# Softmax's division moved to the gate's rows, and the last stage's PSUM banks dealt out anew

## The diff under test

- Softmax's division: the probabilities stay unnormalised. The gate stays in rows (gate_rows, one query on each partition), and its 128 columns of a head are multiplied by 1/total (the new stage "scale"). The matmul that transposes them is now part of the head's probability-value step, into free columns 256 to 384 of the same bank; VectorE multiplies the product by it from PSUM. The turns of the gate's blocks are gone.
- ScalarE, not VectorE, copies half of the product out of PSUM (pv_sum).
- From block GB0 on, projections alternate between banks 0 and 1. Bank 3 becomes a second turn bank (from the turn of kb on), so a turn waits for the read of the last but one; bank 2 takes the product of every second head from head 9 on.

```diff
+LATE_RING, PV_BANK_2, TURN_BANK_2 = 2, 2, 3
 for _b in BLOCKS:
-    _banks = [(_ring + i) % RING for i in range(_n)]
+    _late = BLOCKS.index(_b) >= BLOCKS.index("GB0")
+    if _b == "GB0":
+        EARLY_READ, _ring = dict(_last), 0
+    _banks = [(_ring + i) % (LATE_RING if _late else RING) for i in range(_n)]
...
-B_STAGES = {"scores": 0, "least": 1, "exp": 2, "norm": 3, "pv": 10, "pv_sum": 11, "y_hi": 13, "y_lo": 14}
+B_STAGES = {"scores": 0, "least": 1, "exp": 2, "norm": 3, "scale": 8, "pv": 10, "pv_sum": 11, "y_hi": 13, "y_lo": 14}
...
-            if what[0] in "QG":
+            if what[0] == "Q":
...
+def second_bank(n):
+    return n >= FIRST_LATE_TURN and (n - FIRST_LATE_TURN) % 2 == 1
...
             def turn_tiles(step, tiles):
                 n = TURNS.index(step)
-                if n:
+                if n == 0:
+                    pe.wait_ge(first_read, 6)
+                elif n <= FIRST_LATE_TURN:
                     pe.wait_ge(turn_read, n)
                 else:
-                    pe.wait_ge(first_read, 6)
+                    pe.wait_ge(turn_read, n - 1)
...
                 elif what == "turn":
-                    pe.wait_ge(norm_ok, h + 1)
+                    pe.wait_ge(exp_ok, h + 1)
...
                     # pv, on TensorE
-                    if h:
+                    pe.wait_ge(scaled, h + 1)
+                    if h > H_A:
+                        pe.wait_ge(y_ok, h - 1)
+                    elif h:
                         pe.wait_ge(y_ok, h)
+                    pv_ps = pv_of(h)
+                    nc.tensor.transpose(pv_ps[:, 2 * P:3 * P], gate_rows[:, bass.ts(h % H_A, P)], ident[:])
...
+                elif what == "pv_sum":      # on ScalarE
+                    act.wait_ge(pv_ok, h + 1)
+                    if h > H_A:
+                        act.wait_ge(yb_lo, h - H_A)
+                    elif h:
+                        act.wait_ge(y_ok, h)
+                    nc.scalar.copy(pv_sum[:], pv_ps[:, P:2 * P]).then_inc(half_ok, 1)
...
             def norm(h):
                 dve.wait_ge(exp_ok, h + 1)
-                ch.link(nc.vector.reciprocal(inv[:], total[:]))
-                w = tiles_of(h) * P
-                nc.vector.tensor_scalar(prob_of(h)[:, 0:w], prob_of(h)[:, 0:w], inv[:], None, ALU.mult).then_inc(norm_ok, 1)
+                if h:
+                    dve.wait_ge(scaled, h)
+                nc.vector.reciprocal(inv[:], total[:]).then_inc(norm_ok, 1)
+
+            def scale(h):
+                dve.wait_ge(norm_ok, h + 1)
+                dve.wait_ge(gated, GATES.index(g_block(h)) + 1)
+                at = bass.ts(h % H_A, P)
+                nc.vector.tensor_scalar(gate_rows[:, at], gate_rows[:, at], inv[:], None, ALU.mult).then_inc(scaled, 1)
 
             def pv(h):
-                dve.wait_ge(pv_ok, h + 1)
-                ch.link(nc.vector.tensor_copy(pv_sum[:], pv_ps[:, P:2 * P]))
+                dve.wait_ge(half_ok, h + 1)
                 ch.link(nc.vector.tensor_tensor(pv_sum[:], pv_ps[:, 0:P], pv_sum[:], ALU.add))
-                dve.wait_ge(turn_read, turn_no("block_turn", g_block(h)) + 1)
-                at = bass.ts(h % H_A, P)
-                y = pv_sum[:] if h >= H_A else y_f[:, at]
-                nc.vector.tensor_tensor(y, pv_sum[:], gate_t[:, at], ALU.mult).then_inc(y_ok, 1)
+                y = pv_sum[:] if h >= H_A else y_f[:, bass.ts(h, P)]
+                nc.vector.tensor_tensor(y, pv_ps[:, 2 * P:3 * P], pv_sum[:], ALU.mult).then_inc(y_ok, 1)
...
                     # gate, on VectorE
-                        nc.vector.tensor_tensor(g1[:], g1[:], g2[:], ALU.mult).then_inc(gated, 1)
+                        if kind(b) == "GB":
+                            dve.wait_ge(y_ok, GROUP * (number(b) + 1))
+                        else:
+                            dve.wait_ge(kb_roped, 1)
+                        nc.vector.tensor_tensor(gate_rows[:, bass.ts(number(b), COL)], g1[:], g2[:], ALU.mult).then_inc(gated, 1)
```

More of the change, by code:

```diff
@@ L158, in make_schedule @@
             first, late = (k1 + 4, 0) if n == 0 else (start[b] + 1, 1)
-            stages += [(first, ("scores", n)), (first + 1, ("least", n)), (first + 2, ("exp", n)), (first + 3, ("norm", n)),
+            stages += [(first, ("scores", n)), (first + 1, ("least", n)), (first + 2, ("exp", n)), (first + 3, ("norm", n)), (first + 3, ("scale", n)),
                        (first + 4 + late, ("turn", n, 0)), (first + 5 + late, ("turn", n, 1))]
@@ L169, in make_schedule @@
                 stages += [(end[b] + 1, ("sigmoid", b)), (end[f"PLE{n}"] + 2, ("gate", b))]
-            if what[0] in "QG":
-                stages.append((end["V7"] + 3 if b == "QB0" else end[b] + (7 if b[0] == "G" else 5 if b == "QB1" else 4), ("block_turn", b)))
+            if what[0] == "Q":
+                stages.append((end["V7"] + 3 if b == "QB0" else end[b] + (5 if b == "QB1" else 4), ("block_turn", b)))
     heavy = [start[b] + i for b in BLOCKS if kind(b) in "KV" and number(b) >= 2 for i in range(8)]
@@ L203 @@
 TURNS = [s for s in SCHEDULE if s[0] in TURN_STAGES]
-SPLIT_TURNS = [s for s in TURNS if s[0] in ("ki_turn", "kb_turn", "v_turn", "turn") or (s[0] == "block_turn" and s[1][0] == "Q")]
 HEADS = [s[1] for s in ORDER_OF["scores"]]
@@ L212, in turn_no @@
     return TURNS.index(stage)
-def split_no(*stage):
-    return SPLIT_TURNS.index(stage)
+FIRST_LATE_TURN = TURNS.index(("kb_turn", 0))
+def second_bank(n):
+    return n >= FIRST_LATE_TURN and (n - FIRST_LATE_TURN) % 2 == 1
 def pool_splits(n):
@@ L310, in build_program @@
     v_t = prob[:, 0:BAND]
-    gate_t = sb("gate_t", [P, SEQ])
+    gate_rows = sb("gate_rows", [P, SEQ])
     by_tile = lambda ap, c: ap[:, 0:KEY_TILES * c].rearrange("p (t c) -> p t c", c=c)
@@ L336, in build_program @@
     s_ps = pair(SCORE_BANK)
-    t_ps, pv_ps = bank[TURN_BANK], bank[PV_BANK]
-    t_tiles = t_ps.rearrange("p (t q) -> p t q", q=P)
+    turn_ps = lambda *stage: bank[TURN_BANK_2 if second_bank(turn_no(*stage)) else TURN_BANK]
+    as_tiles = lambda t_ps: t_ps.rearrange("p (t q) -> p t q", q=P)
+    late_pv = lambda h: h > H_A and h % 2 == 1
+    pv_of = lambda h: bank[PV_BANK_2 if late_pv(h) else PV_BANK]
     first_ps = lambda half, a, b: banks[:, 4 * half:4 * half + 4, a:b]
@@ L367, in build_program @@
     turned, turn_hi, turn_read = sem("turned"), sem("turn_hi"), sem("turn_read")
-    s_ok, band_ok, low_ok, exp_ok, norm_ok, pv_ok, y_ok = (
-        sem("s_ok"), sem("band_ok"), sem("low_ok"), sem("exp_ok"), sem("norm_ok"), sem("pv_ok"), sem("y_ok"))
+    s_ok, band_ok, low_ok, exp_ok, norm_ok, scaled, half_ok, pv_ok, y_ok = (
+        sem("s_ok"), sem("band_ok"), sem("low_ok"), sem("exp_ok"), sem("norm_ok"), sem("scaled"), sem("half_ok"), sem("pv_ok"), sem("y_ok"))
     b_hi, b_lo, yb_hi, yb_lo = sem("b_hi"), sem("b_lo"), sem("yb_hi"), sem("yb_lo")
@@ L695, in turn_tiles @@
                 n = TURNS.index(step)
-                if n:
+                if n == 0:
+                    pe.wait_ge(first_read, 6)
+                elif n <= FIRST_LATE_TURN:
                     pe.wait_ge(turn_read, n)
                 else:
-                    pe.wait_ge(first_read, 6)
+                    pe.wait_ge(turn_read, n - 1)
+                    if n == FIRST_LATE_TURN + 1:
+                        pe.wait_ge(bank_read, EARLY_READ[TURN_BANK_2])
                 for o, t, i in tiles:
@@ L705, in _ @@
                 what = step[0]
+                if what in TURN_STAGES:
+                    t_tiles = as_tiles(turn_ps(*step))
                 if what == "first":
@@ L718, in _ @@
                     b = step[1]
[L719 to L722, removed]
+                    pe.wait_ge(row_ready, [e for e in EVACS if e[0] == "Q"].index(b) + 1)
                     turn_tiles(step, [(t_tiles[:, t, :], g1[:, bass.ts(t, P)], ident[:]) for t in range(4)])
@@ L767, in _ @@
                         pe.wait_ge(b_lo, b_parts.index("v") + 1)
-                    if h:
+                    pe.wait_ge(scaled, h + 1)
+                    if h > H_A:
+                        pe.wait_ge(y_ok, h - 1)
+                    elif h:
                         pe.wait_ge(y_ok, h)
+                    if h == H_A + 1:
+                        pe.wait_ge(bank_read, EARLY_READ[PV_BANK_2])
+                    pv_ps = pv_of(h)
+                    nc.tensor.transpose(pv_ps[:, 2 * P:3 * P], gate_rows[:, bass.ts(h % H_A, P)], ident[:])
                     for i in range(tiles_of(h)):
@@ L806, in _ @@
                 what = step[0]
+                if what in TURN_STAGES:
+                    t_ps = turn_ps(*step)
+                    t_tiles = as_tiles(t_ps)
                 if what == "first":
@@ L889, in _ @@
                     turned_hi(step, [(pt[:, tiles[0]:tiles[-1] + 1, 0, :], t_tiles[:, 0:len(tiles), :])])
+                elif what == "pv_sum":
+                    h = step[1]
+                    pv_ps = pv_of(h)
+                    act.wait_ge(pv_ok, h + 1)
```

(11 more changed lines are left out.)

## The computation

```python
def hybrid_layer(x, p_i, ...):
    proj = x @ w_in + b_in
    qa, ka, va, ga, qb, kb, vb, gb, qi, ki, wi = jnp.split(proj, SPLIT_IDX, axis=-1)
    ya = chunk_relpos_attention(qa, ka, va, rel_bias)      # heads 0-7, a band of 640 keys per core
    ...                                                    # rotary on qb, kb, qi, ki
    yb = indexed_sparse_attention(qb, kb, vb, qi, ki, wi, topk)  # heads 8-15, one shared key/value head
    y = jnp.concatenate([ya * jax.nn.silu(ga), yb * jax.nn.silu(gb)], axis=-1) @ w_out
    ple = jax.nn.sigmoid(x @ w_pg + b_pg) * (p_i @ w_ple)
    return layer_norm(ALPHA * x + y + ple, ln_g, ln_b)

# inside both attentions
pr = jax.nn.softmax(s, axis=-1)
o = einsum(pr, v)
```

## Baseline

| | before |
|---|---|
| time, median of 3 runs | 625.41 us (624.35 to 661.26) |
| the profiled execution's own time | 621.37 us |
| its span, slowest core (core 3) | 619.6 us |
| spans of the 8 cores | 611.1 to 619.6 us |
| mean granted clock of TensorE, cores 0 to 7 | 0.986, 0.981, 0.938, 0.940, 0.981, 0.986, 0.983, 0.982 |
| TensorE matmul, busy | 579.5 us (94%) |
| VectorE, busy | 437.7 us (71%) |
| ScalarE, busy | 292.2 us (47%) |
| GpSimd, busy | 191.5 us (31%) |

### Its profile

How to read it: one execution, slowest core, us unless ns; L and a number is a source line. 1 busy time by engine, 2 the same in 40 slices (tenths; PEclk the granted TensorE clock), 3 DMA queues, 4 the chain that set the end, 5 groups by cost and what they waited for, 6 DMA issues and landing times.

```text
span 619.6 us, 8488 instructions; the slowest of 8 cores (611.1 to 619.6 us)
## 1 busy us (share of the span) xinstructions
PE 579.5 (94%) x3292; PEld 529.1 (85%) x3292; DVE 437.7 (71%) x606; ACT 292.2 (47%) x392; POOL 191.5 (31%) x115
## 2 busy tenths in 40 slices
PE   6999899899999999999999999998888999998992
PEld 5989899678999989999899899997666888887781
DVE  3676652884545767858769765648987888877885
ACT  4555123576422253342452522216774778675650
POOL 2000702356333083172261393311143211123111
PEclk9999899999999999999999999999877888888887
DMA  8657683888213084294393463226886889898752
GB/s 202 195 190 260 186 211 102 269 274 271 69 35 112 34 237 163 68 227 140 121 237 115 146 207 112 77 86 182 255 259 186 187 232 295 203 314 270 265 154 68
DMA packets 32440, 111.74 MB, mean 180 GB/s; under 512 B 3872, under 2 KB 6064, under 8 KB 32016
## 3 DMA queue, kind: packets, MB, share of 16 engines
q1 hardware_dynamic: 30096, 102.32, 52.4%
q0 software_dynamic: 2304, 8.88, 8.2%
HBM read 110.13 MB, written 1.05 MB: 179 GB/s over the span
## 4 chain that ended last, share of the span: by engine, by line
PE 65%; DVE 15%; DMA 10%; ACT 6%; issue 4%; POOL 0%; SPq 0%; ACTq 0%; DVEq 0%
PE banks L617 59%; DMA raw<-in_w_slabs 6%; DVE slab_lo L928 5%; PE banks L701 3%; ACT slab_hi L792 3%; DMA raw<-in_x_t 3%; PE banks L772 2%; DVE x_lo L928 1%; DMA bias_row<-in_b_rows 1%; DVE prob_t L934 1%; ACT x_hi L792 1%; DVE pv_sum L1049 1%; PE banks L773 1%; ACT y_prob L880 1%; PE banks L743 1%
## 5 line engine op out<-in xcount | busy, mean ns | idle before, releaser
L578 POOL TENSOR_TENSOR slab_lo<-raw,slab_hi 128x1024 fp32r<-128x1024 f32 x59 | 146.2, 2485 | 342.6 <-ACT slab_hi L792 342.3
L792 ACT CAST slab_hi<-raw 128x1024 fp32r<-128x1024 f32 (+2 forms) x168 | 156.2, 946 | 93.3 <-DMA raw<-in_w_slabs 40.4
L928 DVE TENSOR_TENSOR slab_lo<-raw,slab_hi 128x1024 fp32r<-128x1024 f32 (+2 forms) x109 | 127.5, 1179 | 44.2 <-ACT slab_hi L792 31.5
L617 PE MATMUL banks<-x_hi,slab_hi 128*128 128x384 f32 (+1 forms) x512 | 121.8, 314 | 1.8 <-DVE masks_band L962 1.8
L617 PE MATMUL banks<-x_hi,slab_lo 128*128 128x384 f32 (+1 forms) x512 | 119.8, 310 | 0.0
L617 PE MATMUL banks<-x_lo,slab_hi 128*128 128x384 f32 (+1 forms) x512 | 119.8, 310 | 0.0
L617 PE MATMUL banks<-slab_hi,x_hi 128*128 128x512 f32 (+1 forms) x286 | 113.1, 395 | 4.4 <-POOL slab_lo L578 1.5
L617 PE MATMUL banks<-slab_hi,x_lo 128*128 128x512 f32 (+1 forms) x286 | 109.4, 383 | 0.0
L617 PE MATMUL banks<-slab_lo,x_hi 128*128 128x512 f32 (+1 forms) x286 | 109.1, 381 | 0.0
L617 PEld LDWEIGHTS banks<-x_hi,slab_hi 128*128 128x128 f32 x512 | 80.3, 189 | 2.9 <-issue 2.1
L617 PEld LDWEIGHTS banks<-x_hi,slab_lo 128*128 128x128 f32 x512 | 79.8, 189 | 0.0
(11 more groups left out here) (183 smaller groups left out, 731.0 us busy)
## 6 DMA issues: line engine op xcount, KB each, us to landing
raw<-in_w_slabs SPq DMA_DIRECT2D x172, 512.0 KB, 5.3
raw<-in_x_t SPq DMA_DIRECT2D x15, 512.0 KB, 5.4
bias_row<-in_b_rows POOLq DMA_DIRECT2D x13, 256.0 KB, 7.1
raw<-in_w_first SPq DMA_DIRECT2D x16, 164.0 KB, 4.0
row<-in_x_own POOLq DMA_DIRECT2D x1, 1024.0 KB, 12.3
toeplitz<-in_toep POOLq DMA_DIRECT2D x8, 128.0 KB, 4.3
kv_b<-in_ln_g POOLq DMA_DIRECT2D x1, 1024.0 KB, 9.6
masks_band<-in_ln_b POOLq DMA_DIRECT2D x1, 1024.0 KB, 13.3
```

Source lines behind the costliest of these rows:

```text
L578: nc.gpsimd.tensor_tensor(l, raw[:, done % RAW, at], f(h), ALU.subtract).then_inc(pool_lo_ok, 1)
L617: last = nc.tensor.matmul(o, ll if p == 2 else lh, rl if p == 1 else rh, start=first and p == 0 and opens, stop=final and p == 2 and closes)
L792: last = nc.scalar.copy(h, raw[:, n % RAW, at])
L928: last = nc.vector.tensor_tensor(l, raw[:, n % RAW, at], f(h), ALU.subtract)
```

## Measured

Run time went down by 1.6%.

The changed kernel took 614.89 us (median of 4 runs, 614.14 to 614.96) against 624.88 us for the kernel before in the same comparison: a ratio of 0.9844, with a 95% interval of 0.9827 to 0.9861. The forecast was 617.4 us, 608 to 626.

A forecast was written before the change was run, and what follows sets the result against it. The prediction took TensorE to bound the last stage, from about 440 us. Of 9.6 us of waits (7.5 behind prob_t's low half, 2.1 behind the scaling) it counted 8: 625.4 - 8 = 617.4 us, range 608 to 626.

The forecast's parts named there:

- What bounds the kernel there: Second attention woven into the last projections: TensorE is the limit; only its idle time, 11.5 us from 440 to 600, can return.
- The wrong step: Last stage: 7.5 us of transposes wait for VectorE's read of prob_t's low half; a second turn bank removes the second turn's wait.
- The division: Last stage: the first turn no longer waits for the scaling of 1024 columns (0.79 us); TensorE's waits behind it are 2.1 us.
- The gate product: VectorE, last stage: 1.07 us for 128 columns, one operand now from PSUM; counted only as slack, no time given.
- The gate's turns: TensorE's transposes stay 16: four for each of four gate blocks before, one for each of 16 heads after; no gain counted.
- The weight stream: Last stage: DMA shares of 0.87 and 0.92 are close behind TensorE, so 8 of the 9.6 us are counted.
- the two waits: TensorE, last stage: 7.5 us behind prob_t's low half and 2.1 us behind the row's scaling, 9.6 us in these two rows.
- The shorter ring: Projections on two banks: normally enough; if VectorE evacuates late, TensorE waits 2 to 3 us at five block starts, time 630 us.
- the sum of 8 us: Whole forecast gain: 8 of the 9.6 us in TensorE's two wait rows of the last stage, nothing from the earlier stages.

## Review

### Why the forecast time was right and its main reason wrong

**The main cause.** The change made the kernel 10.0 us faster (624.88 to 614.89 us), because it keeps the gate in rows and takes the division off the probabilities, which shortens and clears VectorE's queue; the PSUM banks, which its second half deals out anew, have no measurable part in that. The kernel before with the banks alone took 616.0 ± 0.9 us in the mean of four cores against 616.8 ± 1.2, and the changed kernel on the old banks 608.9 ± 2.0; a share of the banks of up to some 2 us would be hidden in these intervals. Between mean core spans on one chip the change gave 8.9 us (616.4 to 607.5). Of these 6.4 us stayed with the gate in rows and the banks alone, when division and copy were both put back (610.0 us), and 2.5 ± 1.6 us went. On another chip, putting the division alone back left a gain of 5.2 us over the kernel before; the copy's own share could not be told from zero. The gate's rows have two parts, each measured by itself on the kernel before (616.1 us): the gate product reading one operand from PSUM gave 3.6 ± 1.0 us (612.5 us), and no longer turning the gate's blocks through the turn bank gave 2.4 ± 0.8 us (613.7 us). That 3.6, 2.4 and 2.5 us nearly sum to 8.9 us supports the split but does not prove it. For the product, rows show the mechanism (0.29 us each time instead of up to 2.48 us); for the turns only the time is shown.

**What bounds the kernel there: right, with a lucky core.** The forecast said that only TensorE's idle time in the last stage can come back, and found 11.5 us from 440 to 600 us on the slowest core. That core ran at a granted clock of 0.81. Core 4, at 0.91 to 1.00, was idle for 22.5 us of the same 160 us, 16.9 us after the change, and the six cores with such a clock were idle for 19.7 to 22.5 us. The ceiling of 11.5 us was too low for them.

**The wrong step: "7.5 us of transposes behind prob_t's low half" would go with a second turn bank.** The wait did go and did not come back as time. With the banks alone the turns' wait for prob_t fell from 11.4 to 0.8 us on core 0, while TensorE's waits in the stage stayed at 20.2 us against 20.9. TensorE waited instead for the scaling, the product's operands, a gate block and the emptying of projection banks, and the kernel took 616.0 us against 616.8. The wait was named after a buffer, but it was a wait for an engine that was late for the next things too: VectorE works in the order of the schedule, is busy for 34 of 40 us there, and waits in that order for ScalarE's halves of the weights. The changed kernel shows the same at its worst place: the first product of the second attention waits 7.4 us for the second turn's low half.

**The division: right in kind, a bit more than its row.** Its wait was 2.1 us on the core that was read and 6.7 us on core 4. With division and copy put back the changed kernel lost 2.5 ± 1.6 us; with the division alone put back it took 611.6 us, 2.7 and 3.5 us more than with the old banks or with one turn bank on the same chip.

**The gate product: seen and not priced.** The forecast noted 1.07 us for 128 columns against 0.79 us for the scaling's 1024, and that the operand moves to PSUM, but put no time to it and called it slack. By its mean it was the largest single term, 3.6 us. On core 3 eight products of 1.07 us are 6.2 us more than eight of 0.29 us, on core 4 the excess is 3.7 us, in VectorE's queue ahead of work that TensorE waits for. Four in the middle of the first attention were as long, up to 2.1 us each; with the change they took 0.29 us too, and the first attention's last values came no earlier (421.1 and 421.2 us in the mean of the cores), as the forecast had it when it counted nothing for the earlier stages.

**The gate's turns: counted on the wrong engine.** The forecast compared transposes with transposes (16 and 16) and found no change. Leaving them out gave 2.4 us. What went with them are four passages through the shared bank, each with a copy of 0.68 us that VectorE makes in its order and that the next turn has to wait for. That this is what the 2.4 us were is argued, not shown: in the profiled execution without these turns the last stage was no shorter (183.1 against 182.8 us from head 7's values to the last addition).

**The weight stream: no brake seen.** The forecast took 1.6 us off the two waits because the DMA was already busy for 0.87 and 0.92 of the two middle stretches. With the change the share was 0.93 in both on core 3, and the time came out shorter than forecast; whether the stream held anything back was not tested.

**The shorter ring: right.** The forecast took two projection banks to be enough. New waits for emptied projection banks came to 4.0 us on core 3, none above 1.9 us, but they cost no time that can be seen: with four banks for projections, one for turns and one for products the mean was 608.9 us, with two for projections and one for turns 608.1.

That the sum of 8 us came near the 10 us is luck: two terms that were left out (3.6 and 2.4 us) took the place of one that was wrong (most of 7.5).

### What to carry to other kernels

When the waits of an engine all end on one late, in-order engine, a second buffer may only move the wait to the next meeting point, as it did here (11.4 us of one wait became 0.8, the sum went from 20.9 to 20.2). Ask what would make the late engine earlier: fewer or shorter instructions in its queue before the one that is waited for. The sum of the waits over the stage tells more of what was gained than the row that names the buffer. And look at the spread of a row's duration (shortest, median, longest) before pricing it: a small operation whose mean is three times its shortest may hold a wait of its own, as the gate product did (1.07 us in the mean, 0.29 at the shortest).

### What the hardware showed

A VectorE product of two SBUF operands, 128 x 128 in float32, took 0.29 us with no GpSimd subtraction beside it, and waited out one that was under way: in the kernel before, on core 4, all 10 products with no GpSimd subtraction beside them took 0.29 us and all six with one took 1.31 to 2.48 us, the last two ending within 0.2 us of GpSimd's own end. With one operand in PSUM, the only edit, all 16 on core 1 took 0.29 us, five of them beside such a subtraction. The Trainium skill, "SBUF — State Buffer", section "SBUF: two separate sides", says that a VectorE operation with two SBUF inputs and a GpSimd operation that reads SBUF exclude each other on a shared port pair, and whichever comes second waits for the whole of the other; these rows agree.

The scaling of 1024 columns from SBUF to SBUF, with one tensor operand, was stretched too: on core 4 it took 0.76 us alone and 2.06 us at 504.9 us, where 1.5 us of it lay beside a GpSimd subtraction. The change made the scaling smaller but did not free it of this: on core 4 of the changed kernel one scaling of 128 columns, 0.29 us in the median, took 1.89 us and ended within 0.1 us of a GpSimd subtraction:

```profile
536.71 2.40 POOL L587 TENSOR_TENSOR x_lo<-raw,x_hi 128x1024 fp32r<-128x1024 f32 x1 [9.21 <-ACT x_hi L811]
537.30 1.89 DVE L1079 TENSOR_SCALAR gate_rows<-gate_rows,inv 128x128 f32<-128x128 f32 x1
```
